# The scatter's operand compared into being on VectorE, the router in two halves, and fuller filling matmuls

**Trace summary.** The page is one execution under the profiler, slowest core; times in us unless marked ns, Lnnn a source line. Parts: engine busy times, 40 slices in busy tenths (PEclk is TensorE's granted clock), DMA queues, the critical chain, the costliest instruction groups (busy, mean ns, idle before and its releaser), DMA issues.

```text
span 1678.8 us, 27364 instructions
## 1 busy us (share of the span) xinstructions
PE 1641.4 (98%) x10889; PEld 1304.3 (78%) x10889; DVE 983.8 (59%) x1705; ACT 678.9 (40%) x1209; POOL 58.1 (3%) x51
## 2 busy tenths in 40 slices
PE   9989999999899999999999999999999999999998
PEld 7769999988699999878898989997454545545444
DVE  7987777669888876588667698755212112121121
ACT  2264444312654443556453578533232222322222
POOL 0100000001000000015100000000000000000000
PEclk9999999999999999999999999999999999999999
DMA  7314666743146667433322334436999999999995
GB/s 287 126 51 152 250 226 226 291 184 117 62 151 254 248 250 292 158 125 110 111 76 101 126 126 150 166 143 259 393 423 422 422 422 422 422 422 422 422 422 211
DMA packets 64013, 404.69 MB, mean 241 GB/s; under 512 B 12976, under 2 KB 14512, under 8 KB 15280
## 3 DMA queue, kind: packets, MB, share of 16 engines
q1 hardware_dynamic: 63488, 401.86, 61.6%
q10 hardware_dynamic: 432, 1.51, 0.3%
HBM read 401.91 MB, written 1.44 MB: 240 GB/s over the span
## 4 chain that ended last, share of the span: by engine, by line
PE 87%; DVE 7%; ACT 4%; issue 1%; DMA 0%; SPq 0%; DVEq 0%; ACTq 0%
PE ps L860 25%; PE ps L1463 21%; PE ps L1002 10%; PE ps L682 7%; PE ps L1454 4%; PE ps L1436 4%; DVE inv L2521 2%; PE ps L1337 1%; PE ps L1369 1%; DVE wlo L2699 1%; DVE big L2582 1%; PE ps L692 1%; PE ps L1400 1%; PE ps L1348 1%; ACT wb L1860 1%
## 5 line engine op out<-in xcount | busy, mean ns | idle before, releaser
L2317 DVE TENSOR_TENSOR wlo<-ring,whi 128x2048 fp32r<-128x2048 f32 x76 | 174.2, 2292 | 59.8 <-ACT whi L1652 58.8
L860 PE MATMUL ps<-hg_hi,wlo 128*128 128x272 f32 (+1 forms) x672 | 191.4, 285 | 0.0
L860 PE MATMUL ps<-hg_hi,whi 128*128 128x272 f32 (+1 forms) x672 | 191.0, 284 | 0.0
L860 PE MATMUL ps<-hn_lo,whi 128*128 128x272 f32 (+1 forms) x672 | 190.8, 284 | 0.0
L1463 PE MATMUL ps<-big 128*64 128x512 f32 x816 | 181.8, 594 | 0.7 <-ACT big L2140 0.7
L1463 PE MATMUL ps<-ring,big 128*64 128x512 f32 x816 | 181.7, 594 | 0.6 <-ACT big L2157 0.6
L1652 ACT ACTIVATE whi<-ring 128x2048 fp32r<-128x2048 f32 x76 | 145.1, 1909 | 74.8 <-PE ps L860 63.5
L2985 DVE TENSOR_TENSOR ylo<-ps,yhi 128x512 fp32r<-128x512 f32 x68 | 47.0, 692 | 173.4 <-ACT yhi L2164 138.4
L1463 PEld LDWEIGHTS ps<-ring,big 128*64 128x64 f32 x816 | 57.1, 137 | 107.9 <-issue 107.5
L1463 PEld LDWEIGHTS ps<-big 128*64 128x64 f32 x816 | 57.4, 137 | 107.0 <-issue 106.6
L2978 DVE SCALAR_TENSOR_TENSOR big<-big,ps 128x256 f32<-128x256 f32 x34 | 16.4, 481 | 205.3 <-ACT big L2153 205.3
(11 more groups left out here) (462 smaller groups left out, 3613.3 us busy)
## 6 DMA issues: line engine op xcount, KB each, us to landing
ring<-in_stream SPq DMA_DIRECT2D x277, 1024.0 KB, 5.1
big<-in_stream SPq DMA_DIRECT2D x102, 1024.0 KB, 11.7
h<-in_xT SPq DMA_DIRECT2D x1, 1088.0 KB, 5.1
out_xT<-h SPq DMA_DIRECT2D x4, 256.0 KB, 2.4
big<-in_consts ACTq DMA_DIRECT2D x1, 896.0 KB, 4.6
cst<-in_consts SPq DMA_DIRECT2D x1, 576.0 KB, 6.2
cs<-in_c_rows SPq DMA_DIRECT2D x1, 512.0 KB, 17.6
big<-in_consts ACTq DMA_DIRECT2D x1, 326.5 KB, 3.9
```

Of the source, the lines that this page charges most:

```text
L860: m = mm(out, a[:, at_:at_ + P], b[:, kept], start=first and i == 0, stop=last and i == 2)
L2317: v.tensor_tensor(wlo[j][:, :], ring[:, j, :], whi[d % 3][:, :], ALU.subtract).then_inc(wlo_ready, 1)
```

**Timings so far.**

| what | value |
|---|---|
| median of 3 runs | 1685.84 us |
| profiled execution, its span | 1680.63 us, 1678.8 us |
| TensorE matmul busy | 1641.4 us (98%) |
| VectorE, ScalarE busy | 983.8 us (59%), 678.9 us (40%) |
| 1200 to 1600 us | TensorE 400.00 us busy of 400, granted clock 1.00 |
| the same stretch, DMA | 419 to 422 GB/s |
| landing of a weight buffer, median | 11.6 and 10.6 us at 1200 to 1260 us; 14.5 and 13.5 us at 1580 to 1640 us |
| SyncE's queue waiting for TensorE (L1463) to free a buffer, 1200 to 1670 us | 343.7 us |
| VectorE idle before the hidden product (L2978) at 1428.38 us | 5.96 us |
| ScalarE copy of `STr` (L2144), one | 381 ns |
| TensorE idle at the turns of V2 and V3 (822.20 and 824.15 us) | 1.38 and 1.32 us |

**Computes.**

```python
def moe_ffn(h, w_router, router_bias, w_gate, w_up, w_down, ws_gate, ws_up, ws_down):
    scores = jax.nn.sigmoid(ht.astype(f32) @ w_router.astype(f32))      # (T, 64)
    sel = scores + router_bias.astype(f32)
    ...                                     # best 4 of 8 groups, then best 8 experts of a token
    wk = wk / jnp.sum(wk, axis=-1, keepdims=True) * ROUTE_SCALE
    combine = jnp.einsum('tk,tke->te', wk, jax.nn.one_hot(eidx, N_EXPERTS, dtype=f32))
    ...
        a = jnp.einsum('td,edf->tef', hb, w_gate)
        u = jnp.einsum('td,edf->tef', hb, w_up)
        return jnp.einsum('tef,efd->td', jax.nn.silu(a) * u * cb[..., None], w_down)
    ...
    shared = (jax.nn.silu(ht @ ws_gate) * (ht @ ws_up)) @ ws_down
    return (routed + shared).reshape(B, S, D)
```

**Patch.** The turning matmuls of `turn_places` go. Its weight columns get a fourth one, the number of the token in each slot, counted from 1 (0 for an empty slot), and VectorE writes `STr` by comparing a row of the numbers 1 to 256 with that number. `STr` lies 80 words lower. The router holds its weights still, moves 256 tokens at a time, and puts even and odd chunks into the two halves of the columns; VectorE copies the result, and two small matmuls add the halves and turn the scores back, after the first four transposes. `keep_busy` reads one 128-column operand four times, has 17 instead of 13 matmuls at the start and two new places at V3. The decay rows use all 128 rows of `gdiag`, which GpSimd zeroes first. One more small load brings the token numbers.

```diff
-     ("STr", BIG0 + 6272, 2, T), ("Sf", BIG0 + 30000, 2, 2 * P)],
+     ("STr", BIG0 + 6192, 2, T), ("Sf", BIG0 + 30000, 2, 2 * P)],
...
-        keep = inv[:, 3, 0:256].bitcast(BF16)
+        keep = inv[:, 3, L - P // 2:L].bitcast(BF16)
+        keep4 = keep.rearrange("p (a b) -> p a b", a=1).to_broadcast([P, 4, P])
...
-                    mm(ps[:, bank, 0:cols], keep[:, 0:P], keep[:, 0:cols], start=True, stop=True)
+                    mm(ps[:, bank, :].rearrange("p (a b) -> p a b", a=4), keep, keep4, start=True, stop=True)
...
-            keep_busy(6, 13)
+            keep_busy(6, 17)
...
-                    m = mm(ps[:, 4 + b, :], ones[0:GH, :], gdiag[0:GH, 2 * b:2 * b + 2, :], start=True, stop=True)
+                    m = mm(ps[:, 4 + b, :], ones, gdiag[:, 2 * b:2 * b + 2, :], start=True, stop=True)
...
             turn_kv("V2")
+            pe.wait_ge(gemm_out, at("V3") + 1)
+            keep_busy(0, 4)
             turn_kv("V3")
+            keep_busy(0, 4)
...
-            pe.wait_ge(loaded2, 48)
-            pe.wait_ge(keep_ready, 2)
+            pe.wait_ge(loaded2, 64)
             keep_busy(4, 14)
-            for t in range(2):
-                for k in range(DC):
-                    pe.wait_ge(hm_ready, DC + k + 1)
-                    m = mm(ps[:, 6, t * EXPERTS:(t + 1) * EXPERTS], hm[:, k, t * P:(t + 1) * P], w_r[:, k, :],
-                           start=k == 0, stop=k == DC - 1)
+            for k in range(DC):
+                half = k % 2
+                pe.wait_ge(hm_ready, DC + k + 1)
+                m = mm(ps[EXPERTS * half:EXPERTS * (half + 1), 6, 0:T], w_r[:, k, :], hm[:, k, :], start=k < 2, stop=k >= DC - 2,
+                       tile_position=(0, EXPERTS * half))
             m.then_inc(router_full, 1)
+            def scores_turned():
+                pe.wait_ge(zeroed, 7)
+                pe.wait_ge(router_act, 1)
+                for t in range(2):
+                    m = mm(ps[:, 6, t * EXPERTS:(t + 1) * EXPERTS], logits[:, t * P:(t + 1) * P], ident2, start=True, stop=True)
+                m.then_inc(router_full, 1)
...
+                if g == 0:
+                    scores_turned()
...
-                for t in range(2):
-                    mm(ps[:, 1, t * P:(t + 1) * P], Sr[:, t, mine], ident_r, start=True, stop=True)
-                for t in range(2):
-                    m = mm(ps[:, 1, T:T + 6], Sr[:, t, mine], wquad[:, t, :, 2 * q:2 * q + 2], start=t == 0, stop=t == 1)
+                    m = mm(ps[:, 1, T:T + 8], Sr[:, t, mine], wquad[:, t, :, 2 * q:2 * q + 2], start=t == 0, stop=t == 1)
...
-                pe.wait_ge(t_out, p + 1)
+                pe.wait_ge(t_out, 2 * p + 2)
...
-                f(STr[:, q, :], ps[:, 1, 0:T], ACT.Copy)
...
+            def places_turned(p, q):
+                dve.wait_ge(t_out, 2 * p + 1)
+                v.tensor_tensor(STr[:, q, :], token_row, ps[:, 1, T + 6:T + 7].to_broadcast([P, T]), ALU.is_equal).then_inc(t_out, 1)
...
                 v.scalar_tensor_tensor(hidt, gsil, wsc[:, q:q + 1], ps[:, 0, T:2 * T], ALU.mult, ALU.mult).then_inc(blk_hid, 1)
+                if q == 0 or not last:
+                    places_turned(p + 1, 1 - q)
                 if q == 0 and not last:
-                    dve.wait_ge(t_full, p + 2)
                     places(quad + 1)
```

More of the change, by code:

```diff
@@ L105 @@
 NCST3 = KE3 + 1
+NPLACE = T + 2
 BIG0 = RING * SLOT + 2 * DC * L
@@ L285, in build @@
         cst3 = region(10368, NCST3)
+        token_row, own_token = region(13000, T), region(13000 + T, 2)
         yhi, ylo, STr, Sf = (rounded[n] for n in ("yhi", "ylo", "STr", "Sf"))
@@ L289, in build @@
         Sr = region(7440, 2 * P).bitcast(BF16).rearrange("p (t s) -> p t s", t=2)
-        ident_r = region(6784, P // 2).bitcast(BF16)
         wpc = region(6912, 3 * NCOL).bitcast(BF16).rearrange("p (t i c) -> p t i c", t=2, i=3)
-        wquad = region(7216, 12).bitcast(BF16).rearrange("p (t i c) -> p t i c", t=2, i=3)
+        wquad = region(7216, 16).bitcast(BF16).rearrange("p (t i c) -> p t i c", t=2, i=4)
         wsum = region(7232, 4)
@@ L309, in build @@
         combT = region(12416, T)
+        logits, ident2 = region(12672, T), region(12928, EXPERTS)
         rt = region(13440, 16, 128)
@@ L646, in weighted_sum, with keep_busy @@
                 return m
-            def keep_busy(bank, n, cols=512):
+            def keep_busy(bank, n):
                 for _ in range(n):
-                    mm(ps[:, bank, 0:cols], keep[:, 0:P], keep[:, 0:cols], start=True, stop=True)
+                    mm(ps[:, bank, :].rearrange("p (a b) -> p a b", a=4), keep, keep4, start=True, stop=True)
             pe.wait_ge(keep_ready, 1)
-            keep_busy(6, 13)
+            keep_busy(6, 17)
             pe.wait_ge(first_loaded, 32)
@@ L2109, in _ @@
             act.dma_start(w_r, w_router_d).then_inc(loaded2, 16)
-            act.dma_start(cst3, consts3_d).then_inc(loaded2, 16)
+            act.dma_start(cst3, consts3_d[:, 0:NCST3]).then_inc(loaded2, 16)
             def merged_high(j):
@@ L2124, in _ @@
             high_of("O3")
+            act.dma_start(region(13000, NPLACE), consts3_d[:, NCST3:]).then_inc(loaded2, 16)
             token_squares()
             shift(1, 24)
-            act.wait_ge(router_full, 1)
+            act.wait_ge(router_full, 2)
             f(rt[:, 0, :], ps[:, 6, 0:P], ACT.Sigmoid).then_inc(router_act, 1)
@@ L2194, in link @@
                 dve.wait_ge(chain_v, Chain.base + Chain.n)
-            v.memset(inv[:, 3, 0:256], 1.0).then_inc(keep_ready, 1)
+            v.memset(inv[:, 3, L - P // 2:L], 1.0).then_inc(keep_ready, 1)
             v.memset(small[:, 59:60], EPS2).then_inc(zeroed, 1)
@@ L2502, in scale_tokens @@
             def scale_tokens(which, root_n, col):
-                if which == 2:
-                    v.memset(inv[:, 3, 0:256], 1.0).then_inc(keep_ready, 1)
                 W(dve, "norm_root", root_n, DEPTH)
@@ L2611, in decays_third @@
                     link(v.tensor_tensor_scan(gt_[0:GH, 5, cc], ones[0:GH, 0:CHUNK], gt_[0:GH, 4, cc], 0.0, ALU.mult, ALU.add))
+                dve.wait_ge(padded, 2)
                 v.tensor_tensor(gdiag[0:GH, :, :], gt_[0:GH, 5:6, :].to_broadcast([GH, GH, T]),
@@ L2865, in _ @@
                 x_added(j)
+            v.tensor_tensor(ident2, ident[:, 0:EXPERTS], ident[:, EXPERTS:P], ALU.add).then_inc(zeroed, 1)
             dve.wait_ge(x_ready, 16)
             scale_tokens(2, 3, 32)
+            dve.wait_ge(router_full, 1)
+            v.tensor_copy(logits, ps[:, 6, 0:T]).then_inc(router_act, 1)
             sc = rt[:, 0, :].rearrange("p (t e) -> p t e", t=2)
@@ L2875, in _ @@
             v.memset(STr[:, 1, :].bitcast(F32), 0.0)
-            v.tensor_copy(ident_r, ident).then_inc(zero_ready, 1)
-            dve.wait_ge(router_act, 1)
+            dve.wait_ge(loaded2, 64)
+            v.tensor_copy(wquad[:, :, 3, :], own_token.rearrange("p (t c) -> p t c", c=1).to_broadcast([P, 2, 4])).then_inc(zero_ready, 1)
+            dve.wait_ge(router_act, 2)
             link(v.tensor_tensor(sel, sc, bias, ALU.add))
@@ L2918, in _ @@
             dve.wait_ge(slot_done, EX0 + 2 - BY_ADA)
-            dve.wait_ge(router_act, 2)
+            dve.wait_ge(router_act, 3)
             v.tensor_tensor(hid[:, :, :].rearrange("p a b -> p (a b)"), esil, ps[:, 1, :], ALU.mult).then_inc(zero_ready, 1)
@@ L2930, in places @@
                 c = slice(4 * quad, 4 * quad + 4) if isinstance(quad, int) else ds(4 * quad, 4)
-                v.tensor_copy(wquad, wpc[:, :, :, c])
+                v.tensor_copy(wquad[:, :, 0:3, :], wpc[:, :, :, c])
                 v.tensor_copy(Sf[:, :, :], Sr).then_inc(place_ready, 1)
@@ L2943, in _ @@
             weight_pieces(0, EXPERTS)
-            dve.wait_ge(router_full, 2)
+            dve.wait_ge(router_full, 3)
             sel2 = rt[:, 10, :].rearrange("p (t e) -> p t e", t=2)
@@ L2985, in pair_on_dve @@
                     v.tensor_tensor(ylo[:, o], ps[:, 3 - half, :], yhi[:, o], ALU.subtract).then_inc(ylo_ready, 1)
+            places_turned(0, 0)
             with dve.Fori(0, FIXED) as t:
@@ L3026, in col @@
                 return tiny[:, o + GH * p:o + GH * p + GH].rearrange("p (a b) -> p a b", b=1).to_broadcast([P, GH, P])
+            pool.wait_ge(slot_done, DEPTH * PE_SLOTS)
+            pool.wait_ge(padded, 1)
+            nc.gpsimd.memset(gdiag[:, :, :], 0.0).then_inc(padded, 1)
             pool.wait_ge(loaded2, 16)
@@ L3146, in constants3 @@
     rows = [before, np.ones((P, P)), np.zeros((P, P)), before, b, b * BS + FAR, np.arange(BS)[None, :],
-            np.arange(T // BS)[None, :] * BS, 3 * i]
+            np.arange(T // BS)[None, :] * BS, 3 * i, np.arange(1, T + 1)[None, :], i + np.array([[1, P + 1]])]
     return np.concatenate([np.broadcast_to(r, (P, r.shape[1])) for r in rows], 1).astype(np.float32)
```

**After the run.** Run time went down by 0.71%.

| | before | after |
|---|---|---|
| timed executions | 1684.01 to 1686.32 us | 1673.55 to 1674.40 us |
| median of 4 | 1685.72 us | 1673.96 us |
| profiled execution, its span | 1680.63 us, 1678.8 us | 1673.84 us, 1672.0 us |

The ratio is 0.9929, interval 0.9914 to 0.9945: 11.8 us less. The two traces differ by only 1678.8 - 1672.0 = 6.8 us. The traced execution of before was 3.4 us shorter than the shortest of its timed ones; what the other executions lose is in no row of that trace.

What follows compares the result with a forecast made beforehand. TensorE was taken to set the pace, mostly in the expert loop of about 500 us. Loop -3.4, router -1.3 and start +0.6 summed to -4.1 us: predicted 1681.7 us, range 1679.2 to 1684.3.

Steps and rivals of the forecast that it cites:

- The base of the sum: Whole kernel: the summed change of -4.1 us, giving a predicted time of 1681.7 us.
- The turning matmuls: Expert loop: removing them from TensorE's chain of waits saves 0.10 us a pair, 34 x 0.10 = 3.4 us.
- the exposed weight load that was feared: Expert loop: second load of the places, hidden behind a wide matmul before, probably brings back part of the removed 0.13 us.
- Moving the operand: Expert loop: placing the operand 80 words lower should do nothing.
- the longer handoff: Expert loop: no wait expected; as strongest way to slower, 0.3 us in each of 34 pairs costs 10 us, 1692 us.
- The weight stream: Expert loop: landing time grows from 11 to 14 us, but a buffer has some 25 us, so the gain stays.
- The router: Router: both token tiles in one pass, less some 0.4 us for turning scores back, save 1.3 us on TensorE.
- The start: Kernel start: four more fillers at 0.44 us each use up the 0.95 us wait for constants, adding about 0.6 us.
- Decay rows and V3: Middle: the longer operand costs nothing, and the two V3 fillers fall into waits of 1.3 to 1.4 us.

**Why the prediction was wrong.**

Forecast were 4.1 us less; the kernel became 11.8 us faster (1685.72 to 1673.96 us, ratio 0.9929). Two causes of like size make up most of it. The expert loop became 4.6 us shorter (500.07 to 495.47 us in the traces), mostly since its turning matmuls are gone; on the old kernel this part alone took it from 1682.28 to 1677.23 us. About 5 us are TensorE's granted clock, which in many executions of the old kernel fell to half at up to four places, and which stands at 1.00 there in the trace of the new one. A traced execution of the old kernel with all four falls spanned 1687.2 us, one without any 1678.8 us. Against this last one the new kernel's 1672.0 us is only 6.8 us shorter, of which the loop makes 4.6 us, the decay rows 1.27 us and the router 0.78 us; the other 5.0 us of the 11.8 us are what the timed executions of the old kernel had lost. Their own clock is not on record; that of 51 other executions of the old kernel is, and such losses go with it: those with a mean granted clock of 0.999 took 1679.54 to 1681.28 us, those with 0.995 or less 1684.59 to 1689.06 us.

Put back one at a time into the new kernel, the old router costs 3.6 us (1677.52 us), the old decay rows without the V3 fillers 2.4 us (1676.41 us), thirteen instead of seventeen fillers at the start 0.8 us (1674.72 us). With the loop's 4.6 us that makes 11.4 us. The sum is near the gain partly by luck: the old kernel's median lay between 1682.28 and 1685.72 us from one set of executions to the next, as they had more or fewer falls.

- **The base of the sum.** The step that failed first: the sum was worked out from one trace, in which the clock stood at 1.00, and taken off the timed 1685.84 us, with no term for the clock. The traced execution had taken 1680.63 us, less than any timed one (1684.01 us at least). The 3 to 6 us between could be seen beforehand, and they were what the fuller matmuls act on.
- **The turning matmuls, forecast at 0.10 us a pair and 3.4 us.** Right for these matmuls: the turning and weight columns went from 0.16 to 0.05 us a pair, 0.11 us x 33 = 3.6 us, and the exposed weight load that was feared is inside the 0.05 us. Missed was that the scatter's matmuls, which read the compared operand at its new address, take 1.8 us less over the loop (68.2 to 66.4 us), while gather and products take about 0.7 us more; that gives the 4.6 us, to 0.1 us. Moving the operand was forecast to do nothing. Whether the scatter's gain is from its address or from the engine that writes it, no run took apart.
- **No wait from the longer handoff, from TensorE by ScalarE to VectorE.** Right: the comparison ends some 9 us before TensorE waits for it, and TensorE has no idle time in the loop.
- **The weight stream, expected to keep up with the shorter loop.** Right: at 421 GB/s (1180 to 1640 us) TensorE is still busy for all 460.00 us.
- **The router, forecast at 1.3 us.** The forecast's own figures, 2.1 - 0.5 - 0.4 us, give 1.2 us. The router itself ends 0.6 us behind the last chunk, near the forecast 0.5 us. Turning the scores back was put at 0.4 us and costs about 0.8 us, so the stretch is 0.78 us shorter. Missed was the larger part: behind the narrow matmuls the clock fell for 6.83 us, which made 2.9 us in the execution traced with the old router.
- **The start, forecast to lose 0.6 us.** The forecast's own figures, four more fillers at 0.44 us less a wait of 0.95 us, give 0.8 us. Wrong in sign. The fillers were all priced at half the clock, but behind its rise they are shorter: seventeen took 6.79 us where thirteen took 5.73 us, and ended before the constants landed at 8.0 us. With only thirteen in the new kernel, three of six executions took some 1.9 us longer, and the one of them that was traced has the clock fall behind the wait that follows the fillers; with seventeen none of four traces has that fall.
- **Decay rows and V3, forecast at nothing.** Wrong twice. Each change between 8-row and 128-row matmuls cost 0.2 us, 1.27 us in all; with the 8-row form put back into the new kernel its pieces take 1.05 and 1.06 us again instead of 0.86 us. And with the old form some executions are 1.6 to 3.7 us longer on top of that (1676.38 to 1678.41 us, the shortest 1674.74 us). Their mean granted clock is 0.997 to 0.999, that of the three shortest 1.000, so these are falls of the clock; that they lie behind the decay rows or V3 is argued from the old kernel's trace, which has them there.

Every clock that the traces record is 1.00 or 0.50 of full speed. The Trainium skill's page "TensorE: Matmul & The Clock Gate", section "What's actually happening", says that the engine's clock is throttled by default and that activity releases it, in two states, half and full; the traces agree. At each change between 8 and 128 rows a piece took 1.06 instead of 0.86 us, and the weight load began with its matmul instead of ahead of it. The Trainium skill's page "TensorEngine Tiling (Array Packing)", section "Key Properties", says that a change of tiling mode drains TensorE; the 0.2 us would fit that if a change of rows is one, which no run here shows.

**What to carry to other kernels.**

Compare the profiled execution's own time with the timed ones before working out any sum from its rows: a trace that is shorter than all of them hides something that the others pay for. Where TensorE waits or works on few rows or columns ahead of dense work, the price can be the half clock behind it as well as the gap: at the router the half clock made 2.9 us and the narrower work itself 0.8 us. Giving the same work fuller matmuls, or filling the gap, can then be worth more than the time that the matmuls themselves lose or save. An operand that a comparison can write on an idle engine needn't be made by TensorE where TensorE sets the pace, as in this loop.

**What was not expected of the hardware.**

The clock falls even where TensorE is recorded as busy: 7.29 of 7.72 us ahead of the fall at the decay rows, with 8-row matmuls among them, and 7.23 of 7.66 us ahead of the one at the router, with 64-column ones. Whether it falls differs between executions of the same code: the kernel before took from 1679.54 to 1689.06 us on one chip, at mean granted clocks of 0.999 to 0.993. A fall lasts 3.41 or 6.83 us in these traces. The short ones cost 1.7 us (start) and 1.6 us (V3), the long ones 3.3 us (decay rows) and 2.9 to 3.0 us (router).

Left open: whether the scatter's operand at the new address, or written by another engine, adds to the loop's gain, and how the gain in the middle divides between decay rows and fillers.
